# Modulation columns as multiply-and-sums on VectorE, and the fused stages' lower weight parts on GpSimd

## The chip, the cores and the metric

The program runs on one core of one Trainium2 chip. The metric is the device time of one execution in microseconds (us). A core has TensorE (PE, matrix products into PSUM), VectorE (DVE), ScalarE (ACT), GpSimd (POOL) and SyncE (SP), whose queue issues transfers here; 16 DMA engines move the data. The engines run by themselves and wait for each other through semaphores.

## The reference, cut to what matters

Four layers over 512 latent and 128 context tokens (640 together, D = 1024). Every sub-layer's input is modulated by two vectors that depend on a condition, one condition for the latent tokens and one for the context tokens:

```python
def modulation(cond, w_mod, b_mod):              # w_mod: 1024 x 6144 per layer
    m = jax.nn.silu(cond) @ w_mod + b_mod
    return jnp.split(m[..., None, :], N_MOD, axis=-1)    # 6 pieces of 1024

def modulate(x, shift, scale):
    return x * (1 + scale) + shift

def deepnorm_residual(x, delta, gate, g, b):
    return layer_norm(DEEPNORM_ALPHA * x + gate * delta, g, b)

# per layer: x <- LN(alpha x + gate * mixer(modulate(x)))
#            x <- LN(alpha x + gate * mlp(modulate(x)))
def squared_relu_mlp(h, w_fc1, w_fc2):
    return jnp.square(jax.nn.relu(h @ w_fc1)) @ w_fc2
```

The mixers are RWKV-7 (layers 0 and 3), attention (layer 1) and gated DeltaNet (layer 2). All is float32.

## The kernel before, in words

Features lie on the 128 partitions in 8 blocks (NB = 8), tokens along the free dimension. `g.mods` holds every modulation value as columns: 4 layers x 6 pieces x 8 blocks, for two conditions each. A product in near float32 is made of three products: a matrix is split into an upper part (the value cast to float32r, by ScalarE) and a lower part (the rest, value minus upper part). Weights come in slabs of 128 x 2048 (1 MB); per slab there is one transfer, one cast (upper, 1.9 us) and one subtraction (lower, 2.3 us on VectorE), then 96 matmuls.

The program is a row of stages, each with a program per engine and a barrier at its end:

1. `start`, `modulation`, `first_modulate`: loads x, constants and the condition, then multiplies the condition by the first 24 of 48 slabs of `w_mod` (2 MB each) on TensorE, two rows at a time (L266), copies the rows out on ScalarE (L279), turns them into columns by TensorE (L254) and adds the bias on VectorE (L290). After it VectorE modulates x (L302).
2. Layer 0 and layer 3: `low_rank`, then `three_projections` (12 slabs of weights, three sources r, k, v of four slabs each). TensorE takes slab n in two units; a source must be split before its first slab. In layer 0 alone (`late_mods`) the other 24 slabs of `w_mod` are worked off between the units (L1192, L1200, L1240, L1293). SyncE loads both kinds of slab in one queue (L342, L1170).
3. `rwkv_heads`, attention or DeltaNet.
4. `sublayer_tail`, the fused stage, once per layer: the mixer's output projection (4 slabs), the norm, the modulation of the MLP's input, the MLP in four quarters of 8 slabs (4 of the first matrix, 4 of the second), the norm and the modulation of the next layer's input. A quarter has 32 half units of 24 matmuls (3.5 us each). Units 0 to 15 give the hidden rows: ScalarE's relu (L812), then VectorE squares, casts and subtracts (L959 to L961). Unit 16 starts the second matrix and needs the hidden rows block by block. Units 16 to 31 are added into x by VectorE (L921, joins). Each unit's bank and each staging buffer is used again after four units. The slab ring has two raw buffers and four for the parts; a lower part (`rest_out`, `rest`, L901 and L905) frees its raw buffer and so allows the transfer two slabs on. GpSimd does nothing here but a few small vectors for the next modulation.

The order on every engine is the order of the code; there is no scheduler. A middle quarter is a loop on the engines.

Of the kernel before, what the change touches and what calls it, by code (L numbers as in the profile page):

```python
# [181 lines left out]
def start(nc, g):  # L182

    with phase(nc, "loaded", "sig") as s, nc.Block() as block:

        @block.sync
        def _(sp):
            sp.dma_start(g.x[:, :, :], blocks(g.d["x_t"])).then_inc(s["loaded"], 16)
            sp.dma_start(g.const[:, :], g.d["consts"]).then_inc(s["loaded"], 16)
            sp.dma_start(g.vec[:, :], g.d["vectors"]).then_inc(s["loaded"], 16)  # L190
            sp.dma_start(g.bmod[:, :], g.d["b_mod_t"]).then_inc(s["loaded"], 16)
            sp.dma_start(g.cond[:, :, :], g.d["cond_t"]).then_inc(s["loaded"], 16)

        @block.scalar
        def _(act):
            act.wait_ge(s["loaded"], 80)
            nc.scalar.activation(g.silu[:, :, :], g.cond[:, :, :], ACT.Sigmoid).then_inc(s["sig"], 1)

        @block.vector
        def _(dve):  # L200
            dve.wait_ge(s["sig"], 1)
            nc.vector.tensor_tensor(g.silu[:, :, :], g.silu[:, :, :], g.cond[:, :, :], ALU.mult)


NS = 512
MOD_STEPS = 6 * D // NS
MOD_BLOCKS = NS // P
MOD_RING = 3
MOD_LATE = 24
MOD_AHEAD = DEPTH * MOD_STEPS - MOD_LATE  # L210


# [7 lines left out]
def selection_table():  # L220

    t = np.zeros((P, 2), np.float32)
    for cond in range(2):
        t[:, cond] = np.arange(P) % 32 == cond
    return t


def modulation(nc, g, n_slabs):

    slabs = list(range(n_slabs))  # L230
    with buffers(nc) as (sb, banks), phase(
            nc, f"w_loaded:{MOD_RING}", "sel_loaded", "padded", "sums_ready", "rows_ready", "cols_ready", "cols_added") as s:
        ring, rows = sb("mod_ring", MOD_RING, NB, NS), sb("mod_rows", 2, NS)
        silu32, sel = sb("silu32", NB, 32), sb("sel", 2)
        bank = banks(4)
        with nc.Block() as block:

            @block.sync
            def _(sp):
                sp.dma_start(sel[:, :], g.d["mod_sel"]).then_inc(s["sel_loaded"], 16)  # L240
                for n, slab_n in enumerate(slabs):
                    if n >= MOD_RING:
                        sp.wait_ge(s["sums_ready"], n - MOD_RING + 1)
                    sp.dma_start(ring[:, n % MOD_RING].rearrange("p k n -> p (k n)"),
                                 g.d["w_mod"][slab_n]).then_inc(s["w_loaded"][n % MOD_RING], 16)

            @block.tensor
            def _(pe):
                def columns_of(n):
                    pe.wait_ge(s["rows_ready"], n + 1)  # L250
                    if n >= 2:
                        pe.wait_ge(s["cols_added"], n - 1)
                    for m in range(MOD_BLOCKS):
                        last = nc.tensor.matmul(bank[2 + n % 2][:, 2 * m:2 * m + 2], rows[:, n % 2, m * P:(m + 1) * P], sel[:, :],  # L254
                                                start=True, stop=True)
                    last.then_inc(s["cols_ready"], 1)

                pe.wait_ge(s["padded"], 2)
                pe.wait_ge(s["sel_loaded"], 16)
                for n in range(len(slabs)):  # L260
                    pe.wait_ge(s["w_loaded"][n % MOD_RING], 16 * (n // MOD_RING + 1))
                    if n >= 2:
                        pe.wait_ge(s["rows_ready"], n - 1)
                    for k in range(NB):
                        kr = slice(32 * (k % 4), 32 * (k % 4) + 32)
                        last = nc.tensor.matmul(bank[n % 2][kr, :], silu32[:, k, :], ring[:, n % MOD_RING, k, :], start=(k < 4),  # L266
                                                stop=(k >= 4))
                    last.then_inc(s["sums_ready"], 1)
                    if n >= 1:
                        columns_of(n - 1)  # L270
                columns_of(len(slabs) - 1)

            @block.scalar
            def _(act):
                for n in range(len(slabs)):
                    act.wait_ge(s["sums_ready"], n + 1)
                    if n >= 2:
                        act.wait_ge(s["cols_ready"], n - 1)
                    nc.scalar.copy(rows[:, n % 2, :], bank[n % 2][:, :]).then_inc(s["rows_ready"], 1)  # L279

            @block.vector
            def _(dve):
                nc.vector.memset(silu32[:, :, :], 0.0).then_inc(s["padded"], 1)
# [13 lines left out]
def modulate_blocks(dve, nc, g, ready, scale, shift, done=None):  # L297

    for b in range(NB):
# [4 lines left out]
        if done is not None:  # L304
            last.then_inc(done, 1)


def first_modulate(nc, g):
    with phase(nc, "unused"), nc.Block() as block:

        @block.vector
# [3411 lines left out]
```

## Time and profile before

| | |
|---|---|
| median of 3 runs | 5493.92 us (5491.04 to 5499.14) |
| the profiled execution | 5496.56 us, span 5494.4 us |
| TensorE busy | 4960.9 us, 90% of the span |
| VectorE, ScalarE, GpSimd busy | 47%, 30%, 12% |
| mean granted TensorE clock | 0.950 of 2.4 GHz |
| moved by DMA | 410.96 MB, mean 75 GB/s |

TensorE's busy time is high all over; what a stage costs is read from what TensorE waits for at its edges. Where the stages lie: opening 0 to 148.5 us, low rank to 187.6, three projections of layer 0 to 448.6, RWKV heads to 1160; fused stages begin at 1160, 2060, near 3423 and at 4928; low rank and three projections of layer 3 lie at 3990 to 4215.

A row of the windows view gives a stretch (from:to, length), the busy us of PE, PEld, DVE, ACT and POOL in it, each with its number of instructions (x), the mean granted TensorE clock, the DMA engines' busy share and GB/s. A row of the timeline gives start, length, engine, line, operation with output and input, and in brackets the engine's idle us ahead of it and what ended them.

### The profile page before, as it was taken

What the parts mean: (1) busy time and instruction counts of PE and PEld (TensorE: products, weight loads), DVE (VectorE), ACT (ScalarE), POOL (GpSimd) and SP (SyncE); (2) the same over time, 40 slices, a digit from 0 to 9 for tenths busy, and PEclk for the clock granted to TensorE, in tenths of its full rate; (3) what the DMA queues carried; (4) which work ended last, traced back from release to release, by engine and by line L of the source; (5) the groups of instructions that cost most, each with busy time, mean ns of one, the idle gap of its engine ahead of it and who ended that gap; (6) DMA issues with size and microseconds to landing.
All of it is one profiled execution on the core that took longest, in us unless ns stands there. A gap on an engine that the chain in (4) does not pass through costs nothing. (4 is left out here: it accounts for less than half of the span.)

```text
span 5494.4 us, 139462 instructions
## 1 busy us (share of the span) xinstructions
PE 4960.9 (90%) x61696; PEld 4544.6 (83%) x61696; DVE 2577.2 (47%) x5300; ACT 1622.5 (30%) x3308; POOL 659.6 (12%) x1169
## 2 busy tenths in 40 slices
PE   6797999979998889999887897999987999979999
PEld 2586888879998778999886786999977888869998
DVE  0524666544443465443215553544462666645444
ACT  1232323232222355211323332511232333324112
POOL 0003334200000000000003221000001433410000
PEclk8898999989999899999998998999998999989999
DMA  9472000021211202211332111222022000012211
GB/s 394 183 290 79 25 27 23 10 86 70 77 69 47 55 2 93 77 69 39 117 103 59 42 37 54 87 77 78 32 101 82 13 27 27 16 52 78 77 69 51
DMA packets 103858, 410.96 MB, mean 75 GB/s; under 512 B 18603, under 2 KB 42539, under 8 KB 73710
## 3 DMA queue, kind: packets, MB, share of 16 engines
q1 hardware_dynamic: 91766, 376.18, 19.7%
q10 hardware_dynamic: 11520, 26.22, 1.2%
q8 instruction: 472, 7.73, 0.6%
q14 instruction: 100, 0.82, 0.0%
HBM read 357.68 MB, written 39.44 MB: 72 GB/s over the span
## 5 line engine op out<-in xcount | busy, mean ns | idle before, releaser
L681 PE MATMUL bank<-src_hi,ring_hi 128*128 128x320 f32 x2560 | 810.3, 317 | 57.2 <-DVE src_lo L911 41.1
L681 PE MATMUL bank<-src_hi,ring_lo 128*128 128x320 f32 x2560 | 796.4, 311 | 1.5 <-issue 1.5
L681 PE MATMUL bank<-src_lo,ring_hi 128*128 128x320 f32 x2560 | 796.5, 311 | 0.0
L681 PE MATMUL bank<-hidden_hi,ring_hi 128*128 128x320 f32 x2048 | 640.8, 313 | 0.0
L681 PE MATMUL bank<-hidden_lo,ring_hi 128*128 128x320 f32 x2048 | 635.2, 310 | 0.0
L681 PE MATMUL bank<-hidden_hi,ring_lo 128*128 128x320 f32 x2048 | 634.3, 310 | 0.0
L681 PEld LDWEIGHTS bank<-src_hi,ring_hi 128*128 128x128 f32 x2560 | 486.1, 190 | 75.8 <-DVE src_lo L911 43.2
L921 DVE SCALAR_TENSOR_TENSOR x<-bank,mods,x 128x192 f32<-128x192 f32 (+2 forms) x480 | 195.2, 436 | 656.3 <-PE bank L681 656.3
L681 PEld LDWEIGHTS bank<-src_lo,ring_hi 128*128 128x128 f32 x2560 | 486.3, 190 | 0.0
L681 PEld LDWEIGHTS bank<-src_hi,ring_lo 128*128 128x128 f32 x2560 | 485.8, 190 | 0.0
L681 PEld LDWEIGHTS bank<-hidden_hi,ring_hi 128*128 128x128 f32 x2048 | 386.8, 189 | 7.6
L376 PE MATMUL bank<-src_hi,ring_hi 128*128 128x320 f32 x1472 | 343.2, 315 | 46.9 <-DVE ring_lo L357 42.1
L681 PEld LDWEIGHTS bank<-hidden_hi,ring_lo 128*128 128x128 f32 x2048 | 385.0, 188 | 0.0
L681 PEld LDWEIGHTS bank<-hidden_lo,ring_hi 128*128 128x128 f32 x2048 | 384.8, 188 | 0.0
L764 ACT CAST ring_hi<-ring 128x2048 fp32r<-128x2048 f32 x128 | 242.3, 1906 | 432.9 <-PE bank L681 421.3
L812 ACT ACTIVATE stage<-bank 128x320 f32<-128x320 f32 x256 | 111.4, 437 | 788.6 <-PE bank L681 778.7
L376 PE MATMUL bank<-src_hi,ring_lo 128*128 128x320 f32 x1472 | 338.4, 311 | 0.0
L376 PE MATMUL bank<-src_lo,ring_hi 128*128 128x320 f32 x1472 | 338.3, 311 | 0.0
L1660 ACT COPY h<-bank 128x256 f32<-128x256 f32 x320 | 119.1, 372 | 716.3 <-DVE h L2076 716.3
L1748 PE MATMUL bank<-h,y 64*64 64x64 f32 x6400 | 267.3, 222 | 62.7 <-DVE y L2059 57.6
L905 DVE TENSOR_TENSOR ring_lo<-ring,ring_hi 128x2048 fp32r<-128x2048 f32 x128 | 292.3, 2287 | 29.5 <-ACT ring_hi L764 29.5
L376 PEld LDWEIGHTS bank<-src_hi,ring_hi 128*128 128x128 f32 x1472 | 247.9, 190 | 70.4 <-issue 63.1
(427 smaller groups left out, 9256.9 us busy)
## 6 DMA issues: line engine op xcount, KB each, us to landing
ring<-w_mlp SPq DMA_DIRECT2D x128, 1024.0 KB, 4.8
mod_ring<-w_mod SPq DMA_DIRECT2D x48, 2048.0 KB, 9.7
ring<-rw_wrkv SPq DMA_DIRECT2D x22, 1024.0 KB, 6.4
rkv<-stage ACTq DMA_DIRECT2D x48, 320.0 KB, 2.2
ring<-dn_win SPq DMA_DIRECT2D x15, 1024.0 KB, 5.0
r_k<-rkv SPq DMA_DIRECT2D x32, 320.0 KB, 3.7
dn_proj<-stage ACTq DMA_DIRECT2D x32, 320.0 KB, 2.2
h<-mixed SPq DMA_DIRECT2D x48, 160.0 KB, 5.3
```

The lines of the kernel that those rows point to most:

```text
L376: last = self.nc.tensor.matmul(acc[h][:, 0:HALF], wt[:, n % 2, k, m * P:(m + 1) * P], x[:, k, h * HALF:(h + 1) * HALF], start=first and q ...
L681: last = nc.tensor.matmul(acc[v % 4][:, 0:HALF], wt[:, slot, k, m * P:(m + 1) * P], src[h][k], start=(k == 0 and q == 0), stop=(k == NB - ...
L764: nc.scalar.copy(w_hi[:, n % SLOTS_W], raw[:, n % 2]).then_inc(s["wh_ready"], 1)
L812: nc.scalar.activation(stage[:, wn % 4, :], acc[wn % 4][:, 0:HALF], ACT.Relu).then_inc(s["relu_out"], 1)
L905: nc.vector.tensor_tensor(w_lo[:, n % SLOTS_W], raw[:, n % 2], w_hi[:, n % SLOTS_W].bitcast(F32), ALU.subtract).then_inc(s["wl_ready"], 1)
L921: last = nc.vector.scalar_tensor_tensor(g.x[:, b, xs], source_bank[:, inner], g.mods[:, gate[sub] + b, c:c + 1], g.x[:, b, xs], ALU.mult, ...
L1660: nc.scalar.copy(flat(xx[:, level % 2, 1, :, :]), four(xt_bank)).then_inc(s["xt_copied"], 1)
L1748: last = nc.tensor.matmul(xt_bank[hr, u * C:(u + 1) * C], y[hr, u, :], x[hr, 1, u, :], start=True, stop=True)
```

## The change

The condition's row goes through the silu once and is stored to DRAM as one row (`silu_row`). Only the first 16 columns (shift and scale of layer 0's mixer) are still made by TensorE, in a new `opening`: eight blocks of 128 x 2048 weights, four products at a time in four parts of a bank. The other columns are made by VectorE: a weight tile lies with its output feature on the partition, the silu row is broadcast to all partitions, and one `scalar_tensor_tensor` multiplies both and sums along the row into one element of `g.mods`; two of them per tile, one for each condition.

- Layer 0's other 32 columns: in its `three_projections`, 32 tiles of 128 x 1024 (512 KB) through two buffers.
- The 48 columns of layer l + 1: in the MLP of layer l's fused stage, 96 tiles of 128 x 512 (256 KB, two halves of each sum), 3 per slab of the first matrix and 5 per slab of the second, 3 and 3 in the last quarter. The first result is thrown away into `choice`, which is set again afterwards.
- In the fused stages the lower parts of all slabs but the first go from VectorE to GpSimd (`rest_out`, `rest`); the loops over quarters become written-out code on SyncE and VectorE.
- SyncE's slab transfers and tile transfers stand in one queue.

```diff
-def start(nc, g):
-def modulation(nc, g, n_slabs):
-def first_modulate(nc, g):
+def opening(nc, g):
+                for k in range(NB):
+                    sp.dma_start(w[:, k, :], g.d["w_mod_first"][k]).then_inc(s["w_loaded"][k], 16)
...
+                for b in range(NB):
+                    sp.dma_start(g.x[:, b, :], g.d["x_t"][b]).then_inc(s["x_loaded"][b], 16)
+                sp.dma_start(g.vec[:, :], g.d["vectors"]).then_inc(s["rest_loaded"], 16)
+                sp.dma_start(g.const[:, :], g.d["consts"]).then_inc(s["rest_loaded"], 16)
...
+                for k in range(NB):
+                    pe.wait_ge(s["w_loaded"][k], 16)
+                    for j in range(4):
+                        last = nc.tensor.matmul(sums[32 * j:32 * j + 32, :], silu32[:, k, :], w[:, k, j * NS:(j + 1) * NS],
+                                                start=(k == 0), stop=(k == NB - 1))
...
+                modulate_blocks(dve, nc, g, lambda b: dve.wait_ge(s["x_loaded"][b], 16), mod_at(0, 1), mod_at(0, 0))
...
 def three_projections(nc, g, w, out, mix, late_mods):
+    BY_SLAB = (1, 1, 3, 2, 4, 4, 4, 2, 4, 4, 3, 0)
...
+                ring.load(sp, 0, 0, 1)
+                ring.load(sp, 0, 0, 2)
+                for n in range(N_SLABS):
+                    if n + 3 < N_SLABS:
+                        ring.load(sp, 0, 0, n + 3)
+                    if late_mods:
+                        load_tiles(n)
...
-                        if late_mods:
-                            if u >= 1:
-                                mod_columns(u - 1)
-                            mod_sums(u)
...
+                    for c in range(2):
+                        last = nc.vector.scalar_tensor_tensor(tile[:, t % 2, :] if c else product[:, :], tile[:, t % 2, :], 1.0, silu[:, c, :], ALU.mult, ALU.mult,
+                                                              accum_out=g.mods[:, n, c:c + 1])
...
 def sublayer_tail(nc, g, wo, w, layer, nxt, load):
+                for n in range(OUT_SLABS):
+                    next_slab(w, 0, n, n + OUT_SLABS - 1)
+                for i in range(QUARTERS):
                     for n in range(PER):
-                        next_slab(w, i, n, n + OUT_SLABS - 1)
+                        ahead, place = divmod(n + OUT_SLABS, PER)
+                        if i + ahead < QUARTERS:
+                            next_slab(w, i + ahead, place, place + OUT_SLABS - 1)
+                        if nxt is not None:
+                            load_tiles(i, n)
...
+                def rest(i, n):
+                    pool.wait_ge(s["wh_ready"], at(i, PER, OUT_SLABS + n + 1))
+                    nc.gpsimd.tensor_tensor(w_lo[:, n % SLOTS_W], raw[:, n % 2], w_hi[:, n % SLOTS_W].bitcast(F32),
+                                            ALU.subtract).then_inc(s["wl_ready"], 1)
...
-                            rest(i, n + 2)
...
                             for wn in range(4 * n, 4 * n + 4):
                                 hidden(link, i, wn, *order[wn])
+                                columns_of(i, n, wn % 4)
```

How the rows move. VectorE in layer 0's three projections, before, around the fourth slab (`mods` are the bias sums, `src_lo` the next source's lower parts):

```order
L368 TENSOR_TENSOR ring_lo<-ring,ring_hi 128x2048
L1293 TENSOR_TENSOR mods<-bank_82,bmod 128x4 x4
L368 TENSOR_TENSOR ring_lo<-ring,ring_hi 128x2048
L1293 TENSOR_TENSOR mods<-bank_82,bmod 128x4 x2
L1286 TENSOR_TENSOR src_lo<-xx,src_hi 128x512
```

The same engine in the changed kernel, a slab with four tiles (`mod_product` and `mod_tile` take the products, `mods` the sums):

```order
L334 TENSOR_TENSOR ring_lo<-ring,ring_hi 128x2048
L1306 SCALAR_TENSOR_TENSOR mod_product,mods<-mod_tile,silu_rows 128x1024
L1306 SCALAR_TENSOR_TENSOR mod_tile,mods<-mod_tile,silu_rows 128x1024
L1306 SCALAR_TENSOR_TENSOR mod_product,mods<-mod_tile,silu_rows 128x1024
L1306 SCALAR_TENSOR_TENSOR mod_tile,mods<-mod_tile,silu_rows 128x1024
L1306 SCALAR_TENSOR_TENSOR mod_product,mods<-mod_tile,silu_rows 128x1024
L1306 SCALAR_TENSOR_TENSOR mod_tile,mods<-mod_tile,silu_rows 128x1024
L1306 SCALAR_TENSOR_TENSOR mod_product,mods<-mod_tile,silu_rows 128x1024
L1306 SCALAR_TENSOR_TENSOR mod_tile,mods<-mod_tile,silu_rows 128x1024
L334 TENSOR_TENSOR ring_lo<-ring,ring_hi 128x2048
```

Between two lower parts there stood small sums; now up to eight long products stand there. SyncE's queue in the same stage, before:

```order
L342 DMA ring<-rw_wrkv 128x2048
L1170 DMA mod_ring<-w_mod 128x4096 x2
L342 DMA ring<-rw_wrkv 128x2048
L1170 DMA mod_ring<-w_mod 128x4096 x2
L342 DMA ring<-rw_wrkv 128x2048
```

and in the changed kernel:

```order
L308 DMA ring<-rw_wrkv 128x2048
L1212 DMA mod_tile<-w_mod 128x1024 x2
L308 DMA ring<-rw_wrkv 128x2048
L1212 DMA mod_tile<-w_mod 128x1024 x4
L308 DMA ring<-rw_wrkv 128x2048
L1212 DMA mod_tile<-w_mod 128x1024 x4
```

A round's tiles still stand behind a slab's transfer, smaller and more of them. VectorE in the fused stage of layer 0, MLP, before, at a slab of the first matrix (the register rows set addresses in its loop):

```order
L904 REGISTER_ALU
L905 TENSOR_TENSOR ring_lo<-ring,ring_hi 128x2048
L958 REGISTER_ALU
L959 TENSOR_TENSOR stage<-stage 128x320
L112 REGISTER_ALU
L960 CAST hidden_hi<-stage 128x320
L112 REGISTER_ALU
L961 TENSOR_TENSOR hidden_lo_16548<-stage,hidden_hi 128x320
L958 REGISTER_ALU
L959 TENSOR_TENSOR stage<-stage 128x320
```

and in the changed kernel:

```order
L972 TENSOR_TENSOR stage<-stage 128x320
L973 CAST hidden_hi<-stage 128x320
L974 TENSOR_TENSOR hidden_lo_15642<-stage,hidden_hi 128x320
L972 TENSOR_TENSOR stage<-stage 128x320
L973 CAST hidden_hi<-stage 128x320
L974 TENSOR_TENSOR hidden_lo_15642<-stage,hidden_hi 128x320
L996 SCALAR_TENSOR_TENSOR choice,mods<-mod_tile,silu_rows 128x512
L996 SCALAR_TENSOR_TENSOR mod_tile,mods<-mod_tile,silu_rows 128x512
L972 TENSOR_TENSOR stage<-stage 128x320
```

The lower part is gone from VectorE's row (it stands in GpSimd's), and two products stand behind three of each slab's four hidden units.

## Rows read from the trace of the kernel before

**Rows 1.** The page's head and its table of engines: busy us, share, instructions.
```profile
span 5494.4 us, 139462 instructions
PE 4960.9 (90%) x61696; PEld 4544.6 (83%) x61696; DVE 2577.2 (47%) x5300; ACT 1622.5 (30%) x3308; POOL 659.6 (12%) x1169
```

**Rows 2.** Opening: one windows row, then timeline rows: start us, us, engine, line, operation.
```profile
0.00:100.00 100.00, 61.43 (x368) 24.59 (x368) 3.85 (x31) 10.28 (x17) 0.19 (x4) 0.83 0.95 395
0.73 0.46 SPq L188 DMA_DIRECT2D x<-x_t  x1
13.05 0.21 ACT L197 ACTIVATE silu<-cond 128x16 f32<-128x16 f32 x1 [11.05 <-DMA cond<-cond_t]
...
136.41 1.92 PE L266 MATMUL bank<-mod_ring,silu 128*32 128x512 f32 x16 [0.32 <-DMA mod_ring<-w_mod]
142.07 5.79 DVE L302 TENSOR_SCALAR h<-x,mods 128x512 f32<-128x512 f32 x16 [1.15 <-PEq L138]
148.51 0.38 SPq L1084 DMA_DIRECT2D low_w<-rw_low  x1
```

**Rows 3.** Windows: low rank, three projections of layer 0 and of layer 3.
```profile
148.51:187.62 39.11, 28.77 (x96) 15.63 (x96) 31.27 (x45) 2.30 (x6) 0.00 (x0) 0.87 0.11 41
187.62:448.60 260.98, 242.93 (x1728) 204.43 (x1728) 74.14 (x140) 73.33 (x134) 0.00 (x0) 0.97 0.71 272
4029.54:4215.20 185.66, 171.88 (x1152) 170.50 (x1152) 67.56 (x86) 60.05 (x110) 0.00 (x0) 0.98 0.31 111
```

**Rows 4.** The same window of layer 0, the instructions on mod_ring, then on mod_rows.
```profile
187.62:448.60 260.98, 47.87 (x384) 10.20 (x384) 0.97 0.71 272
...
187.62:448.60 260.98, 22.85 (x192) 24.09 (x192) 14.07 (x24) 0.97 0.71 272
```

**Rows 5.** Layer 3's three projections at a slab, and the products' nearest form on VectorE.
```profile
4087.63 2.29 DVE L368 TENSOR_TENSOR ring_lo<-ring,ring_hi 128x2048 fp32r<-128x2048 f32 x1 [11.79 <-ACT ring_hi L364]
4093.57 6.79 DVE L1286 TENSOR_TENSOR src_lo<-h,src_hi 128x512 fp32r<-128x512 f32 x16 [3.65 <-ACT src_hi L1249]
...
L1306 DVE SCALAR_TENSOR_TENSOR src<-xx,vec,h x16: 880/886/891, 188.3 to 4045.4; 128x644 f32<-128x644 f32 x16
```

**Rows 6.** Transfers issued from 4045 to 4185 us: KB each, median us to landing.
```profile
ring<-rw_wrkv SPq DMA_DIRECT2D x9, 1024.0 KB, 5.1
rkv<-stage ACTq DMA_DIRECT2D x20, 320.0 KB, 2.2
```

**Rows 7.** Durations in ns, min/median/max, of two-input operations on VectorE and GpSimd.
```profile
L901 DVE TENSOR_TENSOR ring_lo<-ring,ring_hi x12: 2281/2292/2295, 1175.3 to 4954.8; 128x2048 fp32r<-128x2048 f32 x12
L2011 DVE SCALAR_TENSOR_TENSOR bt_kt<-bt_kt,kk x32: 780/800/2152, 478.4 to 4811.2; 128x640 f32<-128x640 f32 x32
L1578 POOL TENSOR_TENSOR h<-h,table x80: 722/728/1793, 495.8 to 4878.5; 128x256 f32<-128x256 f32 x80
L1530 POOL TENSOR_TENSOR head_w_lo<-head_w,head_w_hi x16: 992/997/1002, 457.0 to 4741.2; 128x384 fp32r<-128x384 f32 x16
L1564 POOL TENSOR_TENSOR bt_kt<-bt_kt,gc x32: 1530/1540/2117, 485.0 to 4806.7; 128x640 f32<-128x640 f32 x32
```

**Rows 8.** Timeline of the first fused stage where TensorE takes slab 1.
```profile
1175.32 2.29 DVE L901 TENSOR_TENSOR ring_lo<-ring,ring_hi 128x2048 fp32r<-128x2048 f32 x1 [3.54 <-ACT ring_hi L756]
1177.66 0.41 PE L681 MATMUL bank<-src_hi,ring_hi 128*128 128x320 f32 x1
```

**Rows 9.** Slab 3 of the second quarter, first fused stage: windows row, then timeline.
```profile
1401.80:1415.90 14.10, 14.10 (x98) 14.10 (x97) 7.45 (x13) 3.55 (x5) 0.00 (x0) 1.00 0.20 76
...
1402.20 1.91 ACT L764 CAST ring_hi<-ring 128x2048 fp32r<-128x2048 f32 x1
1406.35 0.48 DVE L959 TENSOR_TENSOR stage<-stage 128x320 f32<-128x320 f32 x1
1407.23 0.49 DVE L961 TENSOR_TENSOR hidden_lo<-stage,hidden_hi 128x320 fp32r<-128x320 f32 x1
1417.31 0.49 DVE L961 TENSOR_TENSOR hidden_lo<-stage,hidden_hi 128x320 fp32r<-128x320 f32 x1
```

More of the change, by code:

```diff
@@ L297, in modulate_blocks @@
+    t = np.zeros((P, 2 * 4), np.float32)
+    for j in range(4):
+        for cond in range(2):
+            t[32 * j + cond, 2 * j + cond] = 1.0
+    return t
 def modulate_blocks(dve, nc, g, ready, scale, shift, done=None):
@@ L491 @@
 SHARED = 5
+MOD_TILES = 2 * 6 * NB
+MOD_K = D // 2
 UNITS_H = 2 * NB
@@ L525, in slab_done, with mod_tiles @@
     return UNITS_H + {0: 6, 1: 8}.get(n, 4 * (n + 1))
+def mod_tiles(i, n):
+    by_slab = {(0, 0): 0, (0, 1): 0, (3, 0): 3, (3, 1): 3}
+    count = lambda i, n: by_slab.get((i, n), 0 if i == 3 else 3 if n < 4 else 5)
+    first = sum(count(a, b) for a in range(QUARTERS) for b in range(PER) if (a, b) < (i, n))
+    return range(first, first + count(i, n))
 def sublayer_tail(nc, g, wo, w, layer, nxt, load):
@@ new lines, in columns_of @@
+                def columns_of(i, n, part):
+                    product = choice[:, :, :].rearrange("p j m -> p (j m)")
+                    tiles = mod_tiles(i, n) if nxt is not None else ()
+                    for t in tiles[len(tiles) * part // 4:len(tiles) * (part + 1) // 4]:
+                        half, f = divmod(t, MOD_TILES // 2)
+                        dve.wait_ge(s["tile_loaded"][t % 2], 16 * (t // 2 + 1))
+                        if t % (MOD_TILES // 2) == 0:
+                            dve.wait_ge(s["rows_loaded"], 32 * (half + 1))
+                        if t:
+                            dve.wait_ge(s["tile_used"], t)
+                        for c in range(2):
+                            into_ = partial[:, f, c:c + 1] if half else g.mods[:, 6 * NB * (layer + 1) + f, c:c + 1]
+                            last = nc.vector.scalar_tensor_tensor(tile[:, t % 2, :] if c else product, tile[:, t % 2, :], 1.0, silu[:, c, :], ALU.mult, ALU.mult,
+                                                                  accum_out=into_)
+                        last.then_inc(s["tile_used"], 1)
@@ L1054, in quarter @@
                             last.then_inc(s["gained_too"], 1)
[L1056 to L1059 removed]
+                for i in range(QUARTERS):
+                    quarter(i, i == 0, i == LAST)
 def chunked(ap):
@@ L1325, in _ @@
                                                            ALU.add).then_inc(s["mixed_v"], 1)
-                    if late_mods and n >= 1:
-                        mods_out(2 * n - 1)
+                    if late_mods:
+                        for t in range(sum(BY_SLAB[:n]), sum(BY_SLAB[:n + 1])):
+                            column(t)
                     if n % SLABS == SLABS - 1 and n + 1 < N_SLABS:
```

336 lines of the change are left out of this document (154 added, 182 removed).

## The prediction, made before the changed kernel ran

> **What bounds the kernel now.** I read the page's table of engines first, then the windows by stage, then the timeline at the seams, and the durations by form last. TensorE is busy for 90% of the span [rows 1], so a change to VectorE, GpSimd and the transfers pays only where TensorE waits, or where it does work that goes away. Two places are of that kind. In the opening (0 to 148.5 us) the transfers run at 395 GB/s with the DMA engines 95% busy [rows 2]: the 24 slabs of 2 MB are the bound and TensorE follows them. In the three projections of layer 0 the stage takes 260.98 us; layer 3 runs the same code without the modulation in 185.66 us [rows 3]. The 75.3 us between them are TensorE's own modulation work (47.87 + 22.85 = 70.7 us [rows 4]) and short waits. Everywhere else, above all in the four fused stages, TensorE is full: 14.10 of 14.10 us in a slab of the MLP [rows 9], and the change leaves its matmuls alone. So the fused stages can lose, and hardly gain.
>
> **The opening.** The first wave of before is 2560 + 898 + 112 + 96 + 8 KB = 3.76 MB; at 395 GB/s that is 9.5 us, it was issued at 0.73 us and the work behind it began at 13.05 us, so 2.8 us are latency [rows 2]. The changed opening moves 8 MB of weights, then x, vectors and constants: 12.16 MB, or 30.8 us, so the last byte lands at 0.7 + 2.8 + 30.8 = 34.3 us, and the eighth weight block (8.5 MB with what stands before it) at 25.0 us. From the start of TensorE on the last slab (136.41) to the start of the modulate (142.07) before takes 5.7 us for the same steps (sums, copy, columns, bias, plus one) [rows 2]; the modulate takes 5.79 us and the next stage's load is issued 0.65 us later (148.51). That makes 25.0 + 5.7 + 5.8 + 0.7 = 37.2 us, behind x (landed at 32) and the constants (34.3). Gain 148.5 - 37.2 = 111.3 us; bounds 105 to 114, by some us of latency either way. The low-rank stage behind it takes 39.1 us as before [rows 3].
>
> **The three projections of layer 0.** Without modulation on TensorE: -75.3 us. What comes in its place is 32 tiles of 512 KB, each with two multiply-and-sums over 1024 elements on VectorE. No row shows that form with a sum. The same operation without it takes 886 ns for 644 elements [rows 5], and VectorE's two-input operations grow by 1.04 ns per element (2292 ns for 2048 against 480 for 320 [rows 7, 9]), so 1.28 us recorded, 1.2 us from start to start, 2.4 us a tile; bounds: 2.4 if the sum is free, 4.6 if each element costs twice. 77 us on VectorE would fit beside its 67.56 us in 185.66 [rows 3]. The chain does not fit so well. SyncE issues, in each round, a slab and then that round's tiles, and the slab waits for VectorE's lower part of the same round. In layer 3 that lower part runs 3.2 to 5.5 us after TensorE began the slab (lower part at 4087.63 to 4089.92 [rows 5]). A 1 MB slab lands in 5.1 us alone, 320 KB in 2.2 us [rows 6], so 512 KB land in about 3.0 us, and behind a slab at 5.1 + 1.3 = 6.3 us. With two buffers the third tile waits for the first's buffer and its own landing: 4 tiles take 10.2 us, 3 take 7.8, 2 take 4.8. A round of four tiles is then 2.2 (lower part) + 6.3 + 10.2 = 18.7 us, against TensorE's 14.1. Following it through BY_SLAB (1, 1, 3, 2, 4, 4, 4, 2, 4, 4, 3, 0), with TensorE starting slab n at T(n): round 2 ends 5.4 us after T(3), round 3 ends 4.6 us after T(4), and only then come the lower parts of the second source (6.8 us for eight, 0.85 for the first [rows 5]), without which TensorE can't begin slab 4: stall 5.5 us. Rounds 4, 5, 6 end 10.5, 15.1 and 16.5 us into the next slab; the second of these makes a lower part late by 3.2 us, and round 7 ends 15.7 us late before the third source's lower parts: stall 16.6 us. Rounds 8 to 10 give 3.2 us again. Sum 28.5 us. Bounds: 0, if the tiles land ahead of what I take, and 84 us with the tile pair at 4.6. So this stage gains 75.3 - 28.5 = 46.8 us.
>
> **The fused stages: the lower parts on GpSimd.** A slab is 2048 elements a partition. GpSimd's two-input rows have 256 elements in 728 ns, 384 in 997 and 640 in 1540 [rows 7], 2.1 ns more per element, hence 4.5 us for 2048 (bounds 2.29 us, VectorE's own, and 997/384 x 2048 = 5.3 us). In the MLP it has 14.1 us per slab and the slab is prepared two slabs ahead, so 2.2 us more hide there. They don't hide at the start of the stage: VectorE's lower part of slab 1 ends at 1177.61, and TensorE takes the slab up at 1177.66 [rows 8] and the other three stages start alike. 4 x 2.2 = +8.9 us. If GpSimd's operation took 5.3 us it would be +12. The lower parts that VectorE gives up (35 x 2.29 us per stage) gave nothing to the path: TensorE waited for none of them in the MLP.
>
> **The fused stages: the products.** 96 tiles of 256 KB in each of three stages, 192 operations of 512 elements, 0.65 us from start to start by the same slope, 1.3 us a tile. In a slab of the first MLP product VectorE has four units of 1.37 us (stage 1406.35 to hidden_lo 1407.72 [rows 9]), 5.5 us, plus three tiles, 3.9 us: 9.4 of 14.1 us; in the second product 2.5 us of joins and five tiles, 6.5 us: 9.0. GpSimd adds to that: the two engines hold each other up. The same form on GpSimd takes 722 to 1793 ns, on VectorE 780 to 2152 [rows 7]; the longest VectorE row is longer by 1372 ns, about a whole operation of GpSimd (1530 to 1540). So GpSimd's 4.5 us can come out of VectorE's time: 13.9 and 13.5 of 14.1 us. It balances, but where it is late counts once a quarter: TensorE, at its 17th unit, needs the 16th hidden unit 3.1 us after it is multiplied. In before: multiplied at 1415.9, hidden at 1417.8, needed at 1419.0, slack 1.2 us [rows 9]. In the changed order a tile's products stand between the hidden units, and the tiles of slab 3 are loaded behind slab 7, which waits for GpSimd's lower part of slab 5: ACT's upper part ends at 1404.1, GpSimd 1408.7 to 1409.1, slab and first tile 5.5 us later at 1414.7, products to 1416.0, hidden unit 15 to 1417.4, products of the second tile to 1418.7, the last hidden unit to 1420.1: 1.1 us late. If GpSimd's next operation, ready at 1418.1, gets in between, it is 4.5 us more, and 9 with the one behind it. There are 3 such places in each of 3 stages (the last stage has no tiles). I take 3 us, between the first and the second case: +27 us, bounds 0 and 9 x 10 = 90.
>
> On the SBUF page, "SBUF — State Buffer", section "Who interferes with whom", the Trainium skill says that the port pair of VectorE and GpSimd is locked for a full instruction, not shared. The rows of both engines above agree with whole-instruction waits; by that rule alone the quarter's end would cost 5.6 us each, 50 us in all.
>
> **Sum.** -111.3 - 75.3 + 28.5 + 8.9 + 27 = -122 us. The profiled execution has a span of 5494.4 and a time of 5496.56 us, so 5374 us for it; the median shown, 5493.92, is 2.6 us lower: 5372 us.
>
> **Rivals.** (A) The chains don't bind: tiles land in time, VectorE keeps ahead of both ends. For it: VectorE is under 70% of every slab by its own work. Against: the order on SyncE's queue. Time 5493.9 - 111.3 - 75.3 + 8.9 = 5316. (B) Slower than before: the sum makes each product cost twice, 2.4 us a tile of 512 and 4.6 of 1024. The place is the MLP: a middle quarter then has 22.4 + 9.8 + 32 x 2.4 = 109 us on VectorE and 36 on GpSimd, of which the joins overlap, 135 against TensorE's 112.7; it decides from about 1.8 us a tile. Two middle quarters and part of the first cost about 54 us a stage, 162 in three, with the quarter ends late by 8 us each (+72), and the three projections get 84 instead of 28.5: 5493.9 - 186.6 + 84 + 9 + 162 + 72 = 5634 us. For it: nothing in the rows; against: the plain form with two float32 inputs in SBUF takes 886 ns for 644 elements, no more than the other two-input operations [rows 5]. (C) The two engines' waits for each other are as bad as the bound: 5372 + 60 = 5432 us. (D) The opening doesn't shrink since 395 GB/s isn't reached with blocks of 1 MB: +10 to 20 us, inside the range.
>
> The Trainium skill, "Vector Engine (DVE) Microarchitecture Reference", section "Points that are easy to get wrong", says that scalar_tensor_tensor with two SBUF sources that aren't bf16 runs at half throughput since no port is left for the accumulator's readback. Rows 5 contradict it for the form without a sum; with a sum no run here shows it. By that rule the result would be rival B's.
>
> **Chances.** Forecast (5345 to 5400) 0.50; A (5310 to 5345) 0.25; C (5400 to 5460) 0.13; B 0.10; the change does nothing on balance 0.02. A measurement here tells 0.2%, 11 us, from nothing. Faster 0.88, same 0.02, slower 0.10. The range, 5312 to 5445, leaves out B and the ends of A and C.
>
> **What would show it.** Right: low_w issued at 36 to 38 us; layer 0's three projections at 205 to 222 us, with TensorE idle before slabs 4 and 8 and the releaser VectorE's src_lo; GpSimd's ring_lo at 4.5 us; TensorE 2 us idle before unit 2 of each fused stage; 1 to 6 us idle before its 17th unit in nine quarters, released by hidden_lo. Wrong: products of 1024 elements over 2 us each (B); three projections at 186 to 190 us (A); waits in the middle of quarters rather than at their ends (C or B).

## The result, and the profile after

The changed kernel takes 5447.85 us (median of 4 runs, 5445.53 to 5454.88) against 5495.68 before (4 runs): a ratio of 0.9916, 95% interval 0.9898 to 0.9933. That is a gain of 48 us where 122 were forecast. The direction was right, the size was not: 5447.85 lies 3 us above the range and 76 us above the forecast.

The page's head and its table of engines after, to be laid beside [rows 1]:

```profile
span 5453.1 us, 138096 instructions
PE 4831.9 (89%) x60616; PEld 4492.0 (82%) x60616; DVE 3083.8 (57%) x6381; ACT 1598.3 (29%) x3262; POOL 1318.6 (24%) x1309
```

VectorE works 507 us more, GpSimd 659 more, and TensorE 129 less. The end of the opening on SyncE's queue, and the windows of the low-rank stage, the three projections of layer 0 and those of layer 3 (columns as in [rows 3]):

```profile
35.30 0.38 SPq L1124 DMA_DIRECT2D low_w<-rw_low  x1
35.30:74.41 39.11, 29.66 (x96) 16.00 (x96) 31.27 (x45) 2.29 (x6) 0.00 (x0) 0.85 0.11 41
74.41:295.91 221.50, 178.68 (x1152) 176.56 (x1152) 142.51 (x217) 60.03 (x109) 0.00 (x0) 0.92 0.49 174
3986.00:4172.07 186.07, 171.64 (x1152) 170.28 (x1152) 67.57 (x86) 60.07 (x110) 0.00 (x0) 0.98 0.31 111
```

The opening gave 113.2 us (148.51 to 35.30 [rows 2]), the three projections 39.5 (260.98 to 221.50 [rows 3]), the low-rank stage nothing. What is missing is in the fused stages. From the first to the last matmul on their weights they took 541.7, 539.2, 544.1 and 541.7 us before and take 576.2, 577.4, 578.2 and 544.2 us now: 109.3 us more. The three that carry products lose 34 to 38 us each, the last one, with GpSimd's lower parts alone, 2.5. What TensorE waited for, by line, over the whole span (engine and line, releaser, us, times, longest):

```profile
PE bank L703 <- DVE hidden_lo L974: 85.3, 9, 10.6
...
PE bank L342 <- DVE src_lo L1295: 30.3, 10, 16.6
...
PE bank L703 <- POOL ring_lo L611: 7.5, 4, 2.3
```

The first line did not exist before. Nine waits of 9.5 us on average: one at the 17th unit, half way through each of the first three quarters, in the three stages with products (the prediction calls this place the quarter's end). One of them, on ScalarE, GpSimd, VectorE and SyncE (timeline: start us, us, engine, line, operation):

```profile
1246.08 0.69 DVE L996 SCALAR_TENSOR_TENSOR choice<-mod_tile,silu_rows 128x512 f32<-128x512 f32 x1 [3.74 <-DMA mod_tile<-w_mod_next]
...
1262.81 4.90 POOL L615 TENSOR_TENSOR ring_lo<-ring,ring_hi 128x2048 fp32r<-128x2048 f32 x1 [9.02 <-ACT ring_hi L786]
1263.14 4.92 DVE L972 TENSOR_TENSOR stage<-stage 128x320 f32<-128x320 f32 x1
1267.74 0.33 SPq L545 DMA_DIRECT2D ring<-w_mlp  x1
1268.11 6.71 SPq L574 DMA_DIRECT2D mod_tile<-w_mod_next  x3
...
1273.15 0.69 DVE L996 SCALAR_TENSOR_TENSOR choice<-mod_tile,silu_rows 128x512 f32<-128x512 f32 x1 [0.40 <-DMA mod_tile<-w_mod_next]
1274.58 0.44 ACT L834 ACTIVATE stage<-bank 128x320 f32<-128x320 f32 x1 [3.08 <-PE bank L703]
1276.89 9.39 POOL L615 TENSOR_TENSOR ring_lo<-ring,ring_hi 128x2048 fp32r<-128x2048 f32 x2 [9.19 <-ACT ring_hi L786]
1276.90 0.49 DVE L972 TENSOR_TENSOR stage<-stage 128x320 f32<-128x320 f32 x1
1277.42 4.51 DVE L973 CAST hidden_hi<-stage 128x320 fp32r<-128x320 f32 x1
1281.97 4.67 DVE L974 TENSOR_TENSOR hidden_lo<-stage,hidden_hi 128x320 fp32r<-128x320 f32 x1
1286.69 0.64 PE L703 MATMUL bank<-hidden_hi,ring_hi 128*128 128x320 f32 x1 [9.15 <-DVE hidden_lo L974]
```

Read it from the top. VectorE idles 3.74 us for a tile two slabs earlier, and is held up for 4.4 us by GpSimd's lower part at 1263.14. That lower part ends at 1267.71, and only then SyncE issues the slab and behind it the tiles; VectorE idles 0.40 us more, and the first tile's products start at 1273.15. Nearly full ever since 1246, it has not caught up: the last hidden unit, whose input was ready at 1275.02, starts at 1276.90. There it meets two GpSimd operations that run back to back from 1276.89, 1.87 us after that input, since ScalarE makes the upper parts that they need right behind it (L786). A unit takes 1.4 us, so one that starts over 0.5 us late meets them. The cast, 0.33 us of work, takes 4.51 us behind the first, and the subtraction, 0.49 us of work, 4.67 behind the second. The windows of that quarter (1163.26:1286.69), of the wait, and of the 3.3 us behind it show a second, smaller cost:

```profile
1163.26:1286.69 123.43, 114.28 (x768) 114.03 (x769) 103.12 (x201) 21.76 (x24) 38.34 (x8) 0.97 0.41 137
1277.24:1286.69 9.45, 0.30 (x3) 0.04 (x2) 9.38 (x4) 1.37 (x1) 9.05 (x2) 0.79 0.38 139
1286.69:1290.00 3.31, 3.31 (x14) 3.31 (x15) 2.94 (x9) 0.00 (x0) 0.00 (x0) 0.57 0.29 82
```

A quarter took 112.7 us and takes 123.4: 9.45 of wait, and 1.3 because TensorE, idle before, goes on at a granted clock of 0.57 in the first 3.3 us, most of it at 1.2 GHz instead of 2.4. Nine times 1.3 are 12 us, the figure that the expectations below use. That is too little, because this place is the mildest of the nine. Over the four fused stages TensorE's busy time grew by 16.6 us, from 2152.5 to 2169.1, for the same matmuls.

The products themselves came out as taken. Durations of the two forms, ns min/median/max (the maximum of the first holds waits for GpSimd, there is no GpSimd work beside the second), then GpSimd's:

```profile
L996 DVE SCALAR_TENSOR_TENSOR choice<-mod_tile,silu_rows x288: 674/686/5160, 1136.3 to 3844.3; 128x512 f32<-128x512 f32 x144
...
L1306 DVE SCALAR_TENSOR_TENSOR mod_product<-mod_tile,silu_rows x32: 1219/1226/1226, 103.2 to 281.2; 128x1024 f32<-128x1024 f32 x32
...
L615 POOL TENSOR_TENSOR ring_lo<-ring,ring_hi x128: 4514/4630/5137, 1063.2 to 5375.4; 128x2048 fp32r<-128x2048 f32 x128
```

### The profile page after: what moved, and what is told of

Same layout as the page of the kernel before. It is cut to its first block and busy times, and to the rows that moved or that the text cites. A ratio compares the mean times of both kernels' runs of the same rounds, so it can differ in the third digit from the quotient of the medians.

```text
span 5453.1 us, 138096 instructions
## 1 busy us (share of the span) xinstructions
PE 4831.9 (89%) x60616; PEld 4492.0 (82%) x60616; DVE 3083.8 (57%) x6381; ACT 1598.3 (29%) x3262; POOL 1318.6 (24%) x1309
## 5 line engine op out<-in xcount | busy, mean ns | idle before, releaser
L615 POOL TENSOR_TENSOR ring_lo<-ring,ring_hi 128x2048 fp32r<-128x2048 f32 x128 | 599.6, 4691 | 1355.9 <-ACT ring_hi L786 1355.9
L703 PE MATMUL bank<-hidden_hi,ring_hi 128*128 128x320 f32 x2048 | 645.6, 315 | 86.7 <-DVE hidden_lo L974 85.3
L703 PEld LDWEIGHTS bank<-src_hi,ring_hi 128*128 128x128 f32 x2560 | 486.9, 190 | 82.4 <-DVE src_lo L924 44.1
L786 ACT CAST ring_hi<-ring 128x2048 fp32r<-128x2048 f32 x128 | 242.2, 1905 | 521.5 <-PE bank L703 521.5
L996 DVE SCALAR_TENSOR_TENSOR choice<-mod_tile,silu_rows 128x512 f32<-128x512 f32 x288 | 304.2, 1056 | 84.7 <-DMA mod_tile<-w_mod_next 82.6
```

The source lines that it names most:

```text
L615: nc.gpsimd.tensor_tensor(w_lo[:, n % SLOTS_W], raw[:, n % 2], w_hi[:, n % SLOTS_W].bitcast(F32), ALU.subtract).then_inc(s["wl_ready"], 1)
L703: last = nc.tensor.matmul(acc[v % 4][:, 0:HALF], wt[:, slot, k, m * P:(m + 1) * P], src[h][k], start=(k == 0 and q == 0), stop=(k == NB - ...
L786: nc.scalar.copy(w_hi[:, n % SLOTS_W], raw[:, n % 2]).then_inc(s["wh_ready"], 1)
L996: last = nc.vector.scalar_tensor_tensor(tile[:, t % 2, :] if c else product, tile[:, t % 2, :], 1.0, silu[:, c, :], ALU.mult, ALU.mult, ac ...
```

## The experiments

All are edits of the changed kernel. "Before" in a ratio is the kernel before, run on the same chip as the experiment; it took 5492.1 to 5495.08 us on the three chips used, so times of different experiments can be compared to within a few us.

**1. The last hidden unit is kept clear of GpSimd's pair.** GpSimd waits for it:

```diff
                             for n in range(PER):
+                                if n == 6:
+                                    pool.wait_ge(s["hidden"], at(i, UNITS_H, UNITS_H))
                                 rest(i, n)
```

> The changed kernel with one wait more: in the fused stages GpSimd's lower part of slab 6 of each quarter waits until VectorE's 16th hidden unit is done. Theory L (two GpSimd operations, the lower parts of slabs 6 and 7, start back to back at 1276.89 us and take the port twice from the 16th hidden unit, 4.51 and 4.67 us): the nine waits of 9.4 to 10.9 us (85.3 us) shrink to about 0.9 us each, because the products between the 15th and 16th unit still make it end at 1278.2 where it is needed at 1277.3; with the low-clock stretches that follow the waits (nine of 7 to 10 us at half clock, about 12 us lost) the time is 5447.9 - 77 - 12 = 5359 us. Rival P (VectorE is simply too full with products and GpSimd's turn would come elsewhere in the quarter): the waits only move, 5420 to 5448 us.

Measured 5401.93 us, ratio 0.9831 (0.9814 to 0.9847), 43 us above theory L. TensorE's waits in the fused stages' matmuls:

```profile
PE bank L705 <- DVE x L936: 33.2, 19, 5.6
PE bank L705 <- DVE hidden_lo L976: 9.5, 9, 2.0
```

The waits for the hidden unit fall from 85.3 to 9.5 us, 1.05 each, as theory L has it. But 33 us of new ones stand in the second half of the quarter, where TensorE waits for a join (the step that empties its bank). Theory L names what held the hidden unit and does not name these. Their rows:

```profile
1278.80 9.96 POOL L615 TENSOR_TENSOR ring_lo<-ring,ring_hi 128x2048 fp32r<-128x2048 f32 x2 [11.25 <-DVE hidden_lo L976]
1283.75 0.33 SPq L545 DMA_DIRECT2D ring<-w_mlp  x1
1284.12 14.28 SPq L574 DMA_DIRECT2D mod_tile<-w_mod_next  x5
1284.20 0.54 DVE L936 SCALAR_TENSOR_TENSOR x<-bank,mods,x 128x320 f32<-128x320 f32 x1
```

Behind the join at 1284.20 VectorE sat idle for 4.54 us: a product stood ahead of the next join, its tile stood behind a slab on SyncE, and the slab stood behind GpSimd.

**2. The products of slab 3 go behind the last hidden unit.** Nothing waits more; VectorE's own order is changed:

```diff
                                 hidden(link, i, wn, *order[wn])
-                                columns_of(i, n, wn % 4)
+                                if n < 3:
+                                    columns_of(i, n, wn % 4)
+                            if n == 3:
+                                for part in range(4):
+                                    columns_of(i, n, part)
```

> The changed kernel with the three product tiles of slab 3 of each quarter put behind the 16th hidden unit on VectorE instead of between the units; transfers and GpSimd as in the changed kernel. Theory L: the 16th unit starts at ScalarE's rectified unit and ends before GpSimd's pair begins, so the waits go: 5447.9 - 85 - 12 = 5351 us, all work kept. Rival P (VectorE too full): the products pushed back make joins or lower parts late in the second half of the quarter, and 5400 us or more is left.

Measured 5412.38 us, ratio 0.9849 (0.9832 to 0.9865). No wait for a hidden unit is left, and 53.3 us of waits for joins (23 times) have come. 61 us too high for theory L: the loss has moved. The products put behind the unit now meet the pair (those at 1274.98 and 1280.22 take 5.13 and 4.90 us instead of 0.69), and VectorE sits idle 129.1 us ahead of products until tiles land. This run does not say which of the two counts.

**3. No tiles and no products in the fused stages** (the columns of layers 1 to 3 are then only the bias):

```diff
 def mod_tiles(i, n):
-    return range(first, first + count(i, n))
+    return range(0)
...
                 def columns_done():
-                    dve.wait_ge(s["tile_used"], MOD_TILES)
-                    nc.vector.tensor_tensor(g.mods[:, here, :], g.mods[:, here, :], partial[:, :, :], ALU.add).then_inc(s["mod_added"], 1)
+                    nc.vector.memset(g.mods[:, here, :], 0.0).then_inc(s["mod_added"], 1)
```

> The changed kernel without the weight tiles and products of the fused stages (their columns are filled with zeros plus bias); the lower parts stay on GpSimd. Theory L: without products in its queue VectorE starts the 16th hidden unit when ScalarE's rectified unit is there (1275.02 in the changed kernel), and ends it 1.3 us later, before GpSimd's pair begins at 1276.89: no waits at the quarters' ends, only the 2.2 us at slab 1 of each stage; time 5447.9 - 85 - 12 = 5351 us, fused stages near 554 us each. Rival M (the GpSimd operations alone, through a shared port, are the cost): the waits of 4.5 to 9.5 us stay, 5400 to 5448 us.

Measured 5335.01 us, one run. TensorE waits for nothing new but 6.3 us in four places at slab 1, and from first to last matmul the fused stages take 538.6 to 543.2 us, not the 554 expected. GpSimd's 4.6 us operations alone cost nothing in the MLP; rival M is out.

**4. The lower parts back on VectorE**, at the places of the kernel before:

```diff
...
-                        for n in range(1, OUT_SLABS):
-                            rest_out(n)
-                        with pool.Fori(0, QUARTERS) as i:
-                            for n in range(PER):
-                                rest(i, n)
...
                     for n in range(2 if first else 0, PER):
+                        if n + 2 < PER:
+                            rest(i, n + 2)
+                        elif not final:
+                            rest(i + 1, n + 2 - PER)
...
```

> The changed kernel with the lower parts of the fused stages' slabs back on VectorE, where the kernel before has them; the products stay on VectorE too. Theory L: GpSimd is idle in the fused stages, no VectorE operation waits for the port; VectorE has 5.5 + 3.9 + 2.3 = 11.7 us of 14.1 in a slab of the first matrix, 2.5 + 6.8 + 2.3 = 11.6 in one of the second, so TensorE waits 0 to 1 us at each of nine quarter ends and not at slab 1 of each stage: 5447.9 - 85 - 12 - 9 + 5 = 5347 us. Rival P (VectorE too full): worse than with GpSimd's help, 5450 us or more.

Measured 5440.18 us, ratio 0.9899 (0.9883 to 0.9916): 93 us above what theory L expected, and hardly better than with GpSimd. There is no GpSimd operation left to wait for, and yet TensorE waits 37.0 us for hidden units and 38.8 for joins. The time could be taken for VectorE being too full (rival P). The rows say no: VectorE is idle where it is late.

```profile
1267.48 0.33 SPq L545 DMA_DIRECT2D ring<-w_mlp  x1
1267.85 6.81 SPq L574 DMA_DIRECT2D mod_tile<-w_mod_next  x3
1272.99 0.69 DVE L989 SCALAR_TENSOR_TENSOR choice<-mod_tile,silu_rows 128x512 f32<-128x512 f32 x1 [2.96 <-DMA mod_tile<-w_mod_next]
...
  DMA mod_tile<-w_mod_next: 341.4, 150
```

The last row is VectorE's idle time ahead of products, 341.4 us in 150 places, until a tile landed. The slab ahead of the tiles waits for the lower part of the same round (1265.17 to 1267.46), so the first tile is issued at 1267.85, its product starts 5 us later, and the hidden units behind it wait. Hence theory Q: the order on SyncE's queue. A slab is not needed for two more rounds, a tile at once.

**5. The tiles ahead of the slab, in the three projections alone:**

```diff
                 for n in range(N_SLABS):
+                    if late_mods:
+                        load_tiles(n)
                     if n + 3 < N_SLABS:
                         ring.load(sp, 0, 0, n + 3)
-                    if late_mods:
-                        load_tiles(n)
```

> The changed kernel with another order on SyncE's queue in layer 0's three projections: each round's tiles are issued ahead of the round's slab (which isn't needed for two more rounds). Theory Q (the tiles' landing behind a slab that waits for VectorE's lower part makes a round of four tiles 20.5 us long, which is what makes the sources' lower parts late): the three waits of TensorE (8.1, 4.6 and 16.8 us) fall to at most 3 us in all and the stage takes 190 to 196 us instead of 221.5; time about 5420 us. Rival V (VectorE's own 142 us in the stage are the limit): the waits stay over 15 us, stage over 210 us.

Measured 5411.44 us, one run. The stage's window:

```profile
75.50:261.10 185.60, 171.72 (x1152) 170.35 (x1152) 142.51 (x217) 60.09 (x109) 0.00 (x0) 0.98 0.58 207
```

185.60 us, what layer 3 takes without any products, better than expected (190 to 196). VectorE's 142.51 us are all hidden: 35.9 us of the stage came from nothing but the order of one queue. 29.0 of them were waits, and 7.0 are TensorE's own busy time, 171.72 us instead of 178.68, at a granted clock of 0.98 instead of 0.92.

**6. Both orders: products behind the last unit, tiles ahead of the slab everywhere, lower parts on GpSimd.**

> Both orders together, lower parts on GpSimd: the slab-3 products behind the 16th hidden unit (as in the run before) and the tiles ahead of the slab on SyncE in the three projections and in the fused stages. Theory Q: the 53 us that TensorE still waited for joins behind products whose tiles were late (VectorE idle 129 us for tiles) go for the most part; what stays is GpSimd taking the port from VectorE for 4.5 us once per slab, which costs 1 to 3.5 us at some places: 5412.4 - 28 (three projections) - 35 = 5350 us, fused stages near 560 us each. Rival M (the port is what makes joins late): the joins' waits stay near 50 us, 5385 us.

Measured 5360.9 us, ratio 0.9766 (0.9746 to 0.9785), within 11 us of theory Q's 5350. The mechanism is borne out only in part: the waits for joins fell from 53.3 to 35.6 us, half as far as theory Q took them, since the three products put behind the unit still fall on GpSimd's pair (1237.82 to 1242.94: 5.12 us for one).

**7. Only SyncE's order turned.** The changed kernel with the edit of experiment 5 and its like in the fused stages (`load_tiles(i, n)` ahead of `next_slab`), and no other:

> The changed kernel with nothing but SyncE's order turned, in the three projections and in the fused stages: each round's tiles ahead of its slab. Lower parts stay on GpSimd, products stay between the units. Theory Q (the late tile of slab 3 is what pushes the 16th hidden unit behind 1276.9 us, where GpSimd's pair begins): with the tile there in time the unit ends by about 1276.5, before the pair, and the nine waits of 9.5 us go; the joins wait as in the run with both orders (35 us): 5361 us, fused stages near 558 us each. Rival L2 (the meeting with GpSimd's pair is fixed by ScalarE's upper parts and the products, not by the tile): the waits of 9 us stay, 5411 us (the run with the order turned in the three projections alone).

Measured 5317.11 us, ratio 0.9679 (0.9663 to 0.9695), 44 us better than theory Q expected and 131 better than the changed kernel. The last unit of a quarter, against the rows of the changed kernel above:

```profile
1230.53 0.69 DVE L996 SCALAR_TENSOR_TENSOR choice<-mod_tile,silu_rows 128x512 f32<-128x512 f32 x1
1231.13 0.69 DVE L996 SCALAR_TENSOR_TENSOR mod_tile<-mod_tile,silu_rows 128x512 f32<-128x512 f32 x1
1231.95 0.49 DVE L972 TENSOR_TENSOR stage<-stage 128x320 f32<-128x320 f32 x1
1232.47 0.33 DVE L973 CAST hidden_hi<-stage 128x320 fp32r<-128x320 f32 x1
1232.84 0.49 DVE L974 TENSOR_TENSOR hidden_lo<-stage,hidden_hi 128x320 fp32r<-128x320 f32 x1
1233.78 9.66 POOL L615 TENSOR_TENSOR ring_lo<-ring,ring_hi 128x2048 fp32r<-128x2048 f32 x2 [9.44 <-ACT ring_hi L786]
...
1150.00:1262.70 112.70, 112.70 (x772) 112.70 (x771) 101.94 (x201) 21.84 (x24) 38.07 (x8) 1.00 0.44 150
```

The unit ends at 1233.33, 0.45 us ahead of GpSimd's pair, and TensorE is full in the quarter. The margin is thin: in eight of the nine places the unit clears the pair by 0.09 to 0.46 us, and in one it still meets it (one wait for hidden_lo, 4.3 us). VectorE's idle time for tiles is no smaller in sum (92.6 us against 82.6 in the changed kernel); what changed is where it lies. Ahead of the 16th hidden unit in the nine places there were 33 us of it in the changed kernel (gaps over 0.15 us), and there are none here. My expectation carried the 35 us of joins over from experiment 6, but those came from the products moved there.

**8. The same order, lower parts on VectorE.**

> Lower parts back on VectorE, products between the units as in the changed kernel, and the tiles ahead of the slab on SyncE in the three projections and the fused stages. Theory Q (in the run with the lower parts on VectorE the engine sat idle for 341 us waiting for tiles that stood behind a slab that waited for VectorE itself): the 76 us of TensorE's waits for hidden units and joins go to 0 to 15 us, since VectorE has 11.7 of 14.1 us of work in each slab; 5440.2 - 28 - 76 - 15 (low clock) + 8 = 5329 us. Rival P (VectorE too full): waits of 40 us or more stay, 5370 us or more.

Measured 5296.5 us, ratio 0.9638 (0.9619 to 0.9656): 33 us better than expected, 151 better than the changed kernel, and the best of all. The fused stages take 539.9, 538.1, 538.8 and 539.9 us, no more than before the change; a quarter, and VectorE's idle time for tiles:

```profile
1250.00:1362.70 112.70, 112.70 (x772) 112.70 (x771) 87.36 (x210) 21.80 (x24) 0.00 (x0) 1.00 0.45 154
...
  DMA mod_tile<-w_mod_next: 14.0, 12
```

VectorE is at 87.4 of 112.7 us with products and lower parts together. It is not too full for both; rival P is out.

**9. GpSimd's operation cut in eight,** in the MLP. It prices the meeting of the two engines:

```diff
-                    nc.gpsimd.tensor_tensor(w_lo[:, n % SLOTS_W], raw[:, n % 2], w_hi[:, n % SLOTS_W].bitcast(F32),
-                                            ALU.subtract).then_inc(s["wl_ready"], 1)
+                    for k in range(NB):
+                        last = nc.gpsimd.tensor_tensor(w_lo[:, n % SLOTS_W, k], raw[:, n % 2, k],
+                                                       w_hi[:, n % SLOTS_W, k].bitcast(F32), ALU.subtract)
+                    last.then_inc(s["wl_ready"], 1)
```

> The changed kernel with each of GpSimd's lower parts in the MLP made by eight operations of 256 elements instead of one of 2048. Theory L (VectorE waits for a whole GpSimd operation each time it meets one, so the price of a meeting is that operation's length): the longest VectorE operations fall from 4.5 to 5.2 us to about 0.7 + 0.7 us, though there are more of them; the 16th hidden unit is late by 3 x 0.7 + 0.9 = 3 us at each of nine places instead of 9.5, and the time is 5447.9 - 58 - 8 = 5382 us, if the rest of the quarter doesn't get worse. Rival F (the two engines share the port's bandwidth, so what counts is the total of elements): the waits and the time stay as in the changed kernel, 5440 to 5460 us.

Measured 5429.12 us, one run; 67.8 us of waits for hidden_lo in the nine places. Neither number fits: the price of one meeting fell as theory L says, but there are many more meetings.

```profile
1274.09 1.02 DVE L974 TENSOR_TENSOR stage<-stage 128x320 f32<-128x320 f32 x1
1275.15 0.74 DVE L975 CAST hidden_hi<-stage 128x320 fp32r<-128x320 f32 x1
1275.92 0.89 DVE L976 TENSOR_TENSOR hidden_lo<-stage,hidden_hi 128x320 fp32r<-128x320 f32 x1
1276.74 1.21 DVE L998 SCALAR_TENSOR_TENSOR choice<-mod_tile,silu_rows 128x512 f32<-128x512 f32 x1
```

Every VectorE operation now takes 0.4 to 0.54 us more than its own time (the cast 0.74 instead of 0.33, the product 1.21 instead of 0.69), somewhat less than a GpSimd piece, which takes 0.69 us from one start to the next where nothing runs beside it. The starts alternate, one GpSimd piece between each two VectorE operations, so each of the five operations from the product to the last unit pays. SyncE's order is the changed kernel's here, so VectorE comes to this place late as before.

## Why the prediction was wrong, by its steps

**The opening: right.** 35.3 us instead of 37.2; gain 113.2 against 111.3 (bounds 105 to 114). TensorE took up the last block at 24.8 us (25.0 foretold); the steps from there to the modulate took 3.9 us instead of 5.7.

**The three projections of layer 0: right, 7 us short.** The loss is 35.9 us (221.50 less the 185.60 of experiment 5) against 28.5. The stalls stand where they were put: before slab 4 8.0 us (5.5 foretold), before slab 7 4.4 (3.2), before slab 8 16.6 (16.6); the last 3.2 didn't come. They add up to 29.0 us. A round of four tiles took about 20.5 us instead of 18.7 (the prediction's 5.1 + 1.3 is 6.4 and not 6.3, which changes nothing). What was left out is the clock, 7.0 us: 0.92 granted over the stage where experiment 5 has 0.98.

**The product's price: right.** 1.22 us for 1024 elements and 0.69 for 512, with 1.15 and 0.61 us from start to start; the sum is free. Rival B fell with it. The Trainium skill, "Vector Engine (DVE) Microarchitecture Reference", "Points that are easy to get wrong", says that this operation runs at half throughput with two SBUF sources that aren't bf16. These rows do not show that, with the sum or without, and the measurement decides.

**Lower parts at slab 1: right.** 7.5 us in four places against 8.9.

**The quarters' ends: the step that failed.** "I take 3 us, between the first and the second case: +27 us, bounds 0 and 9 x 10 = 90." It was 85.3 us, near the upper bound: 9.5 us a place and not 3. The mechanism was the one described, to the operation. The choice of 3 was the error. The prediction's own times had the unit running from 1418.7 to 1420.1 and GpSimd ready at 1418.1, so the meeting was all but certain by them, and all nine places show it, at 9.4 to 10.9 us from one matmul's start to the next. A mean between two cases was taken where there was one. Without the meeting the place costs 1.05 us (experiment 1), against 1.1 foretold. A second term was put at nothing without a reason: the lower clock behind the waits, 16.6 us in the fused stages and 7.0 in the three projections. For the profiled execution the prediction gives 5374; with 58.3 for the ends, 23.6 for the clock, 0.5 for the stalls of the three projections, and 1.9 and 1.4 off for the opening and slab 1, that makes 5453, where 5454.88 was measured. In time and cause it is rival C (5432, from 5400 to 5460, chance 0.13), whose upper end the range of 5312 to 5445 left out.

**What stood behind that step.** The chain "slab and first tile 5.5 us later" was in the prediction, as a term in a sum, and its cause was not weighed as one: the tile's place behind a slab that waits for another engine. The experiments make a square. With SyncE's order as it was, moving the lower parts to VectorE gives 8 us (5447.85 to 5440.18), which is not clear of noise; with the order turned, it gives 21 (5317.11 to 5296.5). Turning the order gives 131 us with the lower parts on GpSimd and 144 with them on VectorE. So the order decides: alone it brings back 131 of the 151 us that separate the changed kernel from the best (36 of them in the three projections, experiment 5). The nine waits needed both, the late products and GpSimd's pair: with the pair out of the way 9.5 of their 85.3 us are left (experiment 1), with the tiles in time 4.3 (experiment 7). Where the slab waits for VectorE itself, late tiles alone make 37.0 us of such waits (experiment 4).

**Of the expectations,** those of experiments 1, 2 and 4 were 43, 61 and 93 us too low: their edits took the meeting of GpSimd with the hidden unit away and left SyncE's order in place. Those of experiments 3, 5, 7 and 8 were 16, 9, 44 and 33 us too high. Rival A's condition, "the chains don't bind", came true in experiment 7, within 1 us of its 5316. That closeness is not luck alone: three of its terms came out, the opening, 185.6 us for the three projections, and 8 us at slab 1.

**GpSimd and VectorE.** What the rows show: a VectorE operation with SBUF operands, the single-input cast too, waits until the GpSimd operation that has begun is over (the cast took 4.51 us beside an operation of 4.6, and 0.74 beside pieces), while a join whose first source is a bank of TensorE took its own 0.54 us at 1284.20 in the middle of GpSimd's pair (1278.80 to 1288.76). The Trainium skill, "SBUF — State Buffer", "Who interferes with whom", says the same of both: a lock for the full instruction, and only against VectorE's operations with two SBUF inputs or in a two-port mode. The trace agrees: both the cast and the two-input subtraction were held up. The prediction priced one such hold, 5.6 us an end; there were two, and 9.5 us. Where no urgent VectorE operation meets the pair, it costs nothing (experiment 3).

**What GpSimd's lower parts still cost in experiment 7.** Its fused stages take 24 us more than those of experiment 8. Of these, 14.9 are waits that experiment 8 does not have (7.6 at slab 1, 4.3 for the one hidden unit, 3.0 for joins) and 7.5 are TensorE's busy time, 2153.1 against 2145.6 us for the same matmuls. The two profiled executions differ by 5 us only, since other stages, which the edit leaves alone, were some 20 us shorter in the one of experiment 7; why is open.

## What to carry to other kernels

Put a transfer that is needed now ahead of one that first has to wait for another engine: where one engine issues both in the order of the code, the second one's wait becomes the first one's. Here that was 131 us. Issuing the tiles from another engine's queue, or giving them more buffers, was not tried. When an engine is late, look whether it is busy or idle ahead of the late operation; here it was idle, and the cure was not less work but another order. A sum of idle time does not show that by itself: look whether it lies ahead of the operation that others wait for. And where a loop nearly repeats its timing, work out whether two operations meet, and take the one answer times its count, not a mean of cases.

## What the runs showed of the hardware

- VectorE and GpSimd take turns by the operation: two GpSimd operations queued back to back held up two VectorE operations in a row (4.51 and 4.67 us, in the changed kernel), each let in between.
- Cutting GpSimd's operation in eight bounds each hold (the longest product 1.28 us instead of 5.16), but each VectorE operation beside it then pays 0.4 to 0.54 us, and TensorE's nine waits fell only from 85.3 to 67.8 us (experiment 9).
- Behind a wait of 9.45 us TensorE went on at a granted clock of 0.57 over the next 3.3 us, which cost 1.3 us more. Over the changed kernel's fused stages its busy time grew by 16.6 us for the same matmuls.
